# Group B of a hybrid encoder step: work by pairs of items instead of single items

## The chip, the cores and the metric

One Trainium2 chip, one core of it. The metric is the device time of one launch in microseconds, the median of several runs. The engines that matter here are TensorE (PE, with its weight loads as PEld), VectorE (DVE), ScalarE (ACT) and GpSimd (POOL); each works through its own list of instructions in order, and they are held together by semaphores alone.

## The reference

One step of a streaming encoder with two layers, batch 1, 1024 prompt frames and 64 new frames behind a cache of 256, model width 1024. Layer 0 has two groups of eight heads of width 64, A (chunk band attention) and B (stick breaking); layer 1 has latent and grouped-query attention; each layer has a ConvFFN. Only group B is touched:

```python
def stick_breaking(q, k, v, q_pos, k_pos):
    z = jnp.einsum('bqhd,bkhd->bhqk', q, k, ...) * (q.shape[-1] ** -0.5)
    vis = k_pos[None, :] < q_pos[:, None]
    log_beta = jnp.where(vis, jax.nn.log_sigmoid(z), NEG_INF)
    log_keep = jnp.where(vis, jax.nn.log_sigmoid(-z), 0.0)
    later = lax.cumsum(log_keep, axis=3, reverse=True) - log_keep
    w = jnp.exp(log_beta + later)
    return jnp.einsum('bhqk,bkhd->bqhd', w.astype(v.dtype), v)
```

So each weight is a "stick" sigmoid(z) times the product of all "keeps" sigmoid(-z) of the later visible keys.

## The kernel before

Activations lie with features on the partitions and frames along the free axis. Group B's eight heads go as four pairs of heads, one pass of a loop for each (`Attend.pairs`, `Sticks`). A pass has 26 **items**. An item is one tile of 128 queries (tile 8: the 64 new frames), one head of the two, and one stretch of at most 512 keys; tiles 0 to 3 have one stretch (128 to 512 keys), tiles 4 to 7 two, the later stretch first (128 to 512 wide, then 512), tile 8 one of 320. Items 2q and 2q+1 are the two heads of the same tile and stretch; they are called pair q here. `ends` maps the last item of a tile to the tile.

What happens to an item:
- TensorE: scores into one of four banks `ps4` (`pe_two_scores`, both heads at once; L1004, and L1011 adds the causal mask on a tile's last stretch).
- ScalarE: keep = sigmoid(-z) into `product(i)` (L1091) and stick = sigmoid(z) into `work(i)` (L1094). The stick of item i overwrites the buffer of item i-4 and so waits until that is turned.
- VectorE: a scan turns keeps into running products (L1131); in tiles with two stretches the last product is carried over (L1134); weight = stick times product (L1136).
- TensorE: the **turn**, transposes of the weights in blocks of 128 keys into `pst[r % 2]` (`pe_turn_item`, L1023).
- ScalarE (first item of a pair) or VectorE (second) reads the turned weights into SBUF (`read_item`, L766).
- TensorE: the **output** of a tile once its items are read, weights times values into `po` (`pe_out`, L1036); ScalarE copies `po` out (`sc_output`, L736).

Between these TensorE computes something else. In passes one to three it is the next pair's q, k and v: nine **results** n = 0..8 (q, k, v times three cuts of 384, 384 and 322 frames), each 8 k-steps of three matmuls (high and low parts of a float32 split), accumulated in the one bank `pot` (`pnext`; `Stream.products`, L304). Before, each result goes in three **portions** of 3, 3 and 2 k-steps, one per item. The first product of result n waits until result n-1 has left the bank. The copy out of the bank (`leave_result`, `Stream.leave`) is ScalarE's for even n (L341) and VectorE's for odd n (L342). ScalarE and GpSimd also split the next weights into high (L318) and low (L324) parts, at the items listed in `SPLITS`.

In the last pass the portions belong to the output projection instead: 18 results of 4 k-steps over items 1 to 25 (`results_at`), through the same bank (`OutProject.products`, L1259), each added to `x` by VectorE (L1293).

The order on every engine is written out by hand, as one loop over s with calls for items at fixed distances: at s, TensorE does scores of items s+2 and s+3 (even s), an output, one portion, the turn of item s-1; ScalarE a copy of a result, keep and stick of item s+2, the read of item s-2; VectorE a copy, a read, and scan plus weight of item s+1.

Of the kernel before, what the change touches and what calls it, by code (L numbers as in the profile page):

```python
# [11 lines left out]
ALU = mybir.AluOpType  # L12
ACT = mybir.ActivationFunctionType
# [7 lines left out]
KT = D_MODEL // P  # L21
# [27 lines left out]
class Norm:  # L49
# [16 lines left out]
    def scalar(self, e, before_high=None):  # L66

        m = self.mem
        for i, (c, k) in enumerate(self.items):
            a, b = self.cols[c]  # L70
            if i >= 4:
                e.wait_ge(self.summed, i - 3)
            if k == 0 and self.arrived:
                self.arrived(e, c)
            e.activation(m.sq[:, i % 4, 0:b - a], self.src(k, a, b), ACT.Square).then_inc(self.squared, 1)  # L75
            if k == self.tiles - 1 and c == 1:
                self.root(e, 0)
        if before_high:
            before_high(e)
        for c in range(len(self.cols)):  # L80
            if c:
                self.root(e, c)
            if self.split:
                self.highs(e, c)
# [17 lines left out]
    def tensor(self, e):  # L102
        m = self.mem
        for i, (c, k) in enumerate(self.items):
            a, b = self.cols[c]
            e.wait_ge(self.squared, i + 1)
            e.matmul(self.bank(c)[:, 0:b - a], m.ones[:, :], m.sq[:, i % 4, 0:b - a],  # L107
                     start=k == 0, stop=k == self.tiles - 1).then_inc(self.summed, 1)
# [119 lines left out]
class Stream:  # L228
# [96 lines left out]

    SPLITS = {2: 8, 5: 9, 8: 10, 11: 11, 14: 12, 18: 13}
    BY_TILE = {2: 8, 6: 9, 8: 10, 12: 11, 14: 12, 18: 13}
# [86 lines left out]
class Attend:  # L414
# [271 lines left out]
    def scalar(self, e, j, more):  # L686
# [6 lines left out]
        for step in range(-1, UNITS + 2):  # L693
            if kind == "A":
                self.sc_weights(e, j, step + 1)
            self.leave_next(e, "s", j, step, more)
            splits = Stream.BY_TILE if kind == "A" else Stream.SPLITS
            if more and not st.latent and step in splits:
# [230 lines left out]
class Sticks(Attend):  # L929
# [42 lines left out]
    def tensor(self, e, j, more):  # L972
        m, st = self.m, self.stream
        self.open(e, j)
        st.wait_left(e, j + self.p0, len(st.results))
        e.wait_ge(m.cache_in, (j + self.p0) * 32 + 32)
        st.wait_moved(e, j + self.p0)
        for s in range(-2, self.per + 3):
            if s % 2 == 0 and s + 2 < self.per:
                self.pe_two_scores(e, j, s + 2)  # L980
            if s == -2:
                self.pe_turn_v(e, j)
            if s - 3 in self.ends:
                self.pe_out(e, j, self.ends[s - 3], more)
            if more and -1 <= s < 26:
                n, part = divmod(s + 1, 3)
                st.products(e, j + self.p0 + 1, KT * n + (0, 3, 6)[part], KT * n + (3, 6, 8)[part])
            elif not more and 0 <= s < self.per:
                self.tail.products(e, 0, 4 * self.results_at(s), 4 * self.results_at(s + 1))
            if 0 <= s - 1 < self.per:  # L990
                self.pe_turn_item(e, j, s - 1)

    def pe_two_scores(self, e, j, i):

# [43 lines left out]
                              skip_group_check=True)  # L1038
        mm.then_inc(self.out, 1)

    SPLITS = {2: 8, 8: 9, 9: 10, 17: 11, 18: 12, 26: 13}

    def leave_result(self, e, who, j, s):

        st = self.stream
        n, part = divmod(s + 1, 3)
        if part == 0 and 1 <= n <= 9 and st.by[n - 1] == who:
            if st.results[n - 1][1] == "v":
                self.wait_v_free(e, j)
            st.leave(e, who, j + self.p0 + 1, n - 1)  # L1050

    def read_item(self, e, who, j, i, more):
        if 0 <= i < self.per and self.use_by[4 + i] == who:
# [4 lines left out]
    def scalar(self, e, j, more):  # L1058
        st = self.stream
        self.open(e, j)  # L1060
        if more:
            st.wait_moved(e, j + self.p0)
        for s in range(-2, self.per + 5):
            if more:
                self.leave_result(e, "s", j, s)
                if s in self.SPLITS:
                    st.split_high(e, j + self.p0, self.SPLITS[s])
            if more and s == self.per:
                e.wait_ge(self.scores, j * self.per + self.per)
                st.move_scalar(e, j + self.p0 + 1)  # L1070
            self.sc_sigmoids(e, j, s + 2)
            if s == -2:
                self.read_v(e, "s", j)
            self.read_item(e, "s", j, s - 2, more)
            if s - 4 in self.ends:
                self.sc_output(e, j, self.ends[s - 4])

    def size(self, i):
        t, h, a, b = self.items[i]
        return self.nq(2 * t), b - a  # L1080

    def sc_sigmoids(self, e, j, i):

        if i >= self.per:
            return
        m, (nq, w) = self.m, self.size(i)
        z = m.ps4[i % 4][0:nq, 0:w]
        e.wait_ge(self.scores, j * self.per + i + 1)
        if i >= 4:
            e.wait_ge(self.probs, j * self.per + i - 3)  # L1090
        e.activation(self.product(i)[0:nq, 512 - w:512], z, ACT.Sigmoid, scale=-1.0).then_inc(self.keep, 1)  # L1091
        if i >= 4:
            e.wait_ge(self.turned, j * len(self.uses) + 4 + i - 3)
        e.activation(self.work(i)[0:nq, 0:w], z, ACT.Sigmoid).then_inc(self.stick, 1)  # L1094

    def vector(self, e, j, more):
        m, st = self.m, self.stream
        self.open(e, j)
        if more:
            st.wait_moved(e, j + self.p0)  # L1100
        for i in (2, 3):
            e.memset(self.product(i)[:, 512:513], 1.0)
        for s in range(-2, self.per + 5):
            if more:
                self.leave_result(e, "v", j, s)
            elif 0 < s <= self.per:
                for n in range(self.results_at(s - 1), self.results_at(s)):
                    self.tail.leave(e, 0, n + 1)
            if more and s == self.per + 1:
                e.wait_ge(self.scores, j * self.per + self.per)  # L1110
                e.wait_ge(self.kv_out, j * 64 + 64)
                st.move_vector(e, j + self.p0 + 1)
            self.read_item(e, "v", j, s - 2, more)
            self.ve_product(e, j, s + 1)
            if s == -2:
                self.read_v(e, "v", j)

    def ve_product(self, e, j, i):

        if not 0 <= i < self.per:  # L1120
            return
        nq, w = self.size(i)
        t, h, a, b = self.items[i]
        all_kept, wk = self.product(i)[0:nq, :], self.work(i)[0:nq, 0:w]
        kept = all_kept[:, 512 - w:512]
        initial = 1.0
        if not self.last(i):
            e.wait_ge(self.carried, j * len(self.carries) + self.carries.index(i - 2) + 1)
            initial = all_kept[:, 512:513]
        e.wait_ge(self.keep, j * self.per + i + 1)  # L1130
        e.tensor_tensor_scan(kept[:, ::-1], kept[:, ::-1], kept[:, ::-1], initial, ALU.mult, ALU.min).then_inc(self.mid1, 1)  # L1131
        e.wait_ge(self.mid1, j * self.per + i + 1)
        if i in self.carries:
            e.tensor_copy(self.product(i + 2)[0:nq, 512:513], kept[:, 0:1]).then_inc(self.carried, 1)  # L1134
        e.wait_ge(self.stick, j * self.per + i + 1)
        e.tensor_tensor(wk, wk, all_kept[:, 512 - w + 1:513], ALU.mult).then_inc(self.probs, 1)  # L1136


def load_caches(e, m, io, p):
# [1105 lines left out]
```

## Time and profile before

| | us |
|---|---|
| runs of the kernel before | 3157.8, 3158.12, 3163.3 (median 3158.12) |
| profiled execution | 3163.8 |
| its span from first to last instruction | 3162.2 |
| group B, four passes | 383.0 to 695.3 of the span |

Busy over the whole span: TensorE 2954.5 us (93%), its weight loads 82%, VectorE 1760.9 (56%), ScalarE 864.7 (27%), GpSimd 674.6 (21%). The mean granted clock of TensorE is 0.97 of full speed.

In the rows further down a line of the timeline is: start in us from the span's start, duration, engine, source line, operation, output <- inputs, shapes, number of like instructions merged into the line, and in brackets the idle time before it with what ended it. Duration of a merged line is from its first start to its last end. Matmul records overlap, and their ends are modelled, so for TensorE the distance from one start to the next says more than durations.

### The profile page before, as it was taken

How to read it: one execution, taken by the hardware profiler on the slowest of the kernel's cores; microseconds unless marked ns; L12 is line 12 of the kernel's file. 1: busy time of each engine (PE TensorE's matmuls, PEld its weight loads, DVE VectorE, ACT ScalarE, POOL GpSimd, SP SyncE). 2: the span in 40 equal slices, each digit the busy share in tenths (PEclk: the TensorE clock that was granted, in tenths of full speed). 3: DMA queues.
4: the chain of work that ended last, by engine and by line, in shares of the span. 5: the costliest groups of instructions: out<-in, count | busy, mean ns of one | idle time of the engine just before them, and what ended most of it. 6: DMA issues, size and time to landing. Idle time of an engine off the chain costs nothing. (4 is left out here: it accounts for less than half of the span.)

```text
span 3162.2 us, 48853 instructions
## 1 busy us (share of the span) xinstructions
PE 2954.5 (93%) x17424; PEld 2587.5 (82%) x17424; DVE 1760.9 (56%) x3218; ACT 864.7 (27%) x1989; POOL 674.6 (21%) x377
## 2 busy tenths in 40 slices
PE   6999999998999999999989898988989999999996
PEld 5877877755999999999988755544579999999995
DVE  4344466753755555555655355656375555555565
ACT  3344444422211111111131143455141111111112
POOL 2111111101333232323231100000043323332230
PEclk8999999999999999999999999999999999999998
DMA  2111111001111111111011100001011111111111
GB/s 95 41 50 55 49 42 37 28 21 53 41 48 43 45 41 48 42 47 41 21 60 34 40 12 6 7 11 27 24 61 48 41 48 41 47 41 48 41 34 57
DMA packets 52800, 127.67 MB, mean 40 GB/s; under 512 B 11760, under 2 KB 19968, under 8 KB 52640
## 3 DMA queue, kind: packets, MB, share of 16 engines
q1 hardware_dynamic: 44160, 108.33, 10.7%
q0 software_dynamic: 5312, 16.80, 1.5%
q8 instruction: 128, 2.10, 0.3%
q10 hardware_dynamic: 3168, 0.18, 0.1%
q14 instruction: 32, 0.26, 0.0%
HBM read 111.52 MB, written 13.76 MB: 40 GB/s over the span
## 5 line engine op out<-in xcount | busy, mean ns | idle before, releaser
L1391 PE MATMUL ps<-hh,wh 128*128 128x384 f32 (+1 forms) x2096 | 690.0, 329 | 15.8 <-DVE hl L183 9.0
L1391 PE MATMUL ps<-hl,wh 128*128 128x384 f32 (+1 forms) x2096 | 688.9, 329 | 0.0
L1391 PE MATMUL ps<-hh,wl 128*128 128x384 f32 (+1 forms) x2096 | 688.3, 328 | 0.0
L1525 POOL TENSOR_TENSOR wl<-raw,wh 128x1024 fp32r<-128x1024 f32 x132 | 382.0, 2894 | 1014.9 <-ACT wh L1459 1014.9
L1391 PEld LDWEIGHTS ps<-hh,wh 128*128 128x128 f32 x2096 | 395.2, 189 | 20.2 <-DVE hl L183 10.9
L1391 PEld LDWEIGHTS ps<-hh,wl 128*128 128x128 f32 x2096 | 395.6, 189 | 0.0
L1391 PEld LDWEIGHTS ps<-hl,wh 128*128 128x128 f32 x2096 | 394.1, 188 | 0.4
L1459 ACT ACTIVATE wh<-raw 128x1024 fp32r<-128x1024 f32 x132 | 138.6, 1050 | 429.2 <-PE pot L1425 295.9
L1469 ACT ACTIVATE tail<-u 128x2 f32<-128x2 f32 x88 | 17.9, 203 | 713.2 <-DVE u L1579 713.2
L1597 DVE SCALAR_TENSOR_TENSOR gates<-u,par,gates 128x1090 f32<-128x1090 f32 x88 | 203.9, 2317 | 3.1
L1612 DVE TENSOR_TENSOR x<-pst,x 128x384 f32<-128x384 f32 (+1 forms) x264 | 139.5, 535 | 92.7 <-PE pst L1425 91.0
L1425 PE MATMUL pst<-gh,wh 128*128 128x322 f32 (+1 forms) x528 | 175.6, 333 | 14.5 <-DVE x L1612 14.5
L304 PE MATMUL pot<-hh_mix,wh_mix 128*128 128x384 f32 (+1 forms) x504 | 183.8, 365 | 4.4 <-DVE k_next L342 2.5
L1578 DVE TENSOR_TENSOR u<-ps,rms_ffn 128x256 f32<-128x256 f32 x88 | 37.4, 425 | 244.8 <-PE ps L1391 244.8
L1425 PE MATMUL pst<-gl,wh 128*128 128x322 f32 (+1 forms) x528 | 173.7, 329 | 0.0
L1425 PE MATMUL pst<-gh,wl 128*128 128x322 f32 (+1 forms) x528 | 173.4, 328 | 0.0
L304 PE MATMUL pot<-hh_mix,wl_mix 128*128 128x384 f32 (+1 forms) x504 | 168.8, 335 | 0.0
L304 PE MATMUL pot<-hl_mix,wh_mix 128*128 128x384 f32 (+1 forms) x504 | 168.7, 335 | 0.0
L1576 DVE TENSOR_TENSOR u<-ps,rms_ffn 128x384 f32<-128x384 f32 x176 | 96.7, 551 | 122.3 <-PE ps L1391 122.2
L324 POOL TENSOR_TENSOR wl_mix<-w,wh_mix 128x512 fp32r<-128x512 f32 x50 | 66.2, 1326 | 420.0 <-ACT wh_mix L318 420.0
L1259 PE MATMUL pot<-o,w 128*128 128x384 f32 (+1 forms) x336 | 130.7, 510 | 9.7 <-DVE x L1293 9.7
L1307 PE MATMUL ps<-o,w 128*128 128x384 f32 (+1 forms) x432 | 132.4, 468 | 1.0 <-ACT o L736 0.5
(315 smaller groups left out, 5918.6 us busy)
## 6 DMA issues: line engine op xcount, KB each, us to landing
raw<-in_ffn_w SPq DMA_DIRECT2D x132, 512.0 KB, 3.3
w<-in_w SPq DMA_DIRECT2D x64, 256.0 KB, 2.6
raw_mix<-in_w SPq DMA_DIRECT2D x12, 512.0 KB, 3.5
w<-in_w_out SPq DMA_DIRECT2D x16, 256.0 KB, 2.7
strip<-in_bias POOLq DMA_DIRECT2D x5, 640.0 KB, 4.5
x<-in_x SPq DMA_DIRECT2D x4, 768.0 KB, 9.3
out_y<-x SPq DMA_DIRECT2D x2, 1536.0 KB, 6.5
out_bv<-vt POOLq DMA_DIRECT2D x4, 512.0 KB, 3.0
```

The costliest lines, as they stand in the source:

```text
L304: mm = e.matmul(bank[:, 0:b - a], y[:, half % 3, at], x[:, k, a:b], start=start, stop=last and y is m.wl)
L324: e.tensor_tensor(m.wl[:, i % 3, :], m.w[:, i % 3, :], m.wh[:, i % 3, :].bitcast(F32), ALU.subtract).then_inc(self.low, 1)
L1259: mm = e.matmul(m.pnext[:, 0:b - a], m.w[:, self.slot(n // 3), k * P:(k + 1) * P], m.o[:, k, a:b], start=k == 0, stop=k == self.half - 1)
L1307: mm = e.matmul(m.ps[pb][:, off:off + b - a], m.w[:, self.slot(w), k * P:(k + 1) * P], m.o[:, self.half * (w // KT) + k, a:b], start=k == ...
L1391: mm = e.matmul(bank[:, 0:b - a], w[:, n % 3, k * P:(k + 1) * P], x[:, k, a:b], start=k == 0 and first, stop=k == KT - 1 and w is m.wl)
L1425: mm = e.matmul(bank[:, 0:b - a], w[:, n % 3, col:col + P], x[:, 2 * par + k, a:b], start=k == 0 and first, stop=k == 1 and w is m.wl)
L1459: e.activation(m.wh[:, s, :], m.raw[:, s, :], ACT.Copy).then_inc(self.high, 1)
L1525: e.tensor_tensor(m.wl[:, n % 3, :], m.raw[:, n % 3, :], m.wh[:, n % 3, :].bitcast(F32), ALU.subtract).then_inc(self.low, 1)
L1576: e.tensor_tensor(row[:, 2 + a:2 + b], bank[:, 0:b - a], rms[:, 0:b - a], ALU.mult).then_inc(self.left, 1)
L1578: e.tensor_tensor(row[:, 2 + a:2 + SEQ], bank[:, 0:SEQ - a], rms[:, 0:SEQ - a], ALU.mult)
L1597: e.scalar_tensor_tensor(out[:, :], row[:, 2:T + 2], w(2), out[:, :], ALU.mult, ALU.add).then_inc(self.conv, 1)
L1612: e.tensor_tensor(m.x[:, mt, a:b], bank[:, 0:b - a], m.x[:, mt, a:b], ALU.add).then_inc(self.banks_free, 1)
```

## The change

All engines go through group B by steps p of a pair instead of single items. At step p TensorE does the scores of pair p+1, the output of the tile that ended with pair p-2, one portion, and the turns of both items of pair p-1, one after the other. A portion in passes one to three is now a whole result (8 k-steps; steps -1, 0, 5, 10) or half of one, as `PORTIONS` lists; `LEFT` says at which step a finished result is copied out of the bank. In the last pass the portion of item 2p stands ahead of the two turns and that of item 2p+1 behind them. ScalarE's two sigmoids are taken apart (`sc_keep`, `sc_stick`): both keeps of a pair, the read of item 2p-2, both sticks, an output. VectorE's scan and weight are taken apart too (`ve_run`, `ve_weight`): a copy of a result, both scans, the read of item 2p-1, both weights; in the last pass the sum into `x` for item 2p stands between the read and the weights. Two weight splits are now made at one step where they stood at neighbouring items.

```diff
@@ -975,20 +975,33 @@
         st.wait_left(e, j + self.p0, len(st.results))
         e.wait_ge(m.cache_in, (j + self.p0) * 32 + 32)
         st.wait_moved(e, j + self.p0)
-        for s in range(-2, self.per + 3):
-            if s % 2 == 0 and s + 2 < self.per:
-                self.pe_two_scores(e, j, s + 2)
-            if s == -2:
+        for p in range(-1, self.per // 2 + 2):
+            if 2 * p + 2 < self.per:
+                self.pe_two_scores(e, j, 2 * p + 2)
+            if p == -1:
                 self.pe_turn_v(e, j)
-            if s - 3 in self.ends:
-                self.pe_out(e, j, self.ends[s - 3], more)
-            if more and -1 <= s < 26:
-                n, part = divmod(s + 1, 3)
-                st.products(e, j + self.p0 + 1, KT * n + (0, 3, 6)[part], KT * n + (3, 6, 8)[part])
-            elif not more and 0 <= s < self.per:
-                self.tail.products(e, 0, 4 * self.results_at(s), 4 * self.results_at(s + 1))
-            if 0 <= s - 1 < self.per:
-                self.pe_turn_item(e, j, s - 1)
+            if 2 * p - 3 in self.ends:
+                self.pe_out(e, j, self.ends[2 * p - 3], more)
+            if more:
+                for n, k0, k1 in self.PORTIONS.get(p, ()):
+                    st.products(e, j + self.p0 + 1, KT * n + k0, KT * n + k1)
+            else:
+                self.pe_tail(e, 2 * p)
+            if 0 < p <= self.per // 2:
+                self.pe_turn_item(e, j, 2 * p - 2)
+                self.pe_turn_item(e, j, 2 * p - 1)
+            if not more:
+                self.pe_tail(e, 2 * p + 1)
+
+    PORTIONS = {-1: ((0, 0, 8),), 0: ((1, 0, 8),), 1: ((2, 0, 4),), 2: ((2, 4, 8),), 3: ((3, 0, 4),), 4: ((3, 4, 8),),
+                5: ((4, 0, 8),), 6: ((5, 0, 4),), 7: ((5, 4, 8),), 8: ((6, 0, 4),), 9: ((6, 4, 8),), 10: ((7, 0, 8),),
+                11: ((8, 0, 4),), 12: ((8, 4, 8),)}
+    LEFT = {p + 1: n for p, portions in PORTIONS.items() for n, _, k1 in portions if k1 == KT}
+    SPLITS = {0: (8,), 3: (9, 10), 8: (11, 12), 13: (13,)}
+
+    def pe_tail(self, e, s):
+        if 0 <= s < self.per:
+            self.tail.products(e, 0, 4 * self.results_at(s), 4 * self.results_at(s + 1))
 
     def pe_two_scores(self, e, j, i):
 
@@ -1038,16 +1051,13 @@
                               skip_group_check=True)
         mm.then_inc(self.out, 1)
 
-    SPLITS = {2: 8, 8: 9, 9: 10, 17: 11, 18: 12, 26: 13}
-
-    def leave_result(self, e, who, j, s):
-
-        st = self.stream
-        n, part = divmod(s + 1, 3)
-        if part == 0 and 1 <= n <= 9 and st.by[n - 1] == who:
-            if st.results[n - 1][1] == "v":
+    def leave_result(self, e, who, j, p):
+
+        st, n = self.stream, self.LEFT.get(p)
+        if n is not None and st.by[n] == who:
+            if st.results[n][1] == "v":
                 self.wait_v_free(e, j)
-            st.leave(e, who, j + self.p0 + 1, n - 1)
+            st.leave(e, who, j + self.p0 + 1, n)
 
     def read_item(self, e, who, j, i, more):
         if 0 <= i < self.per and self.use_by[4 + i] == who:
@@ -1060,38 +1070,47 @@
         self.open(e, j)
         if more:
             st.wait_moved(e, j + self.p0)
-        for s in range(-2, self.per + 5):
+        for p in range(-1, self.per // 2 + 2):
             if more:
-                self.leave_result(e, "s", j, s)
-                if s in self.SPLITS:
-                    st.split_high(e, j + self.p0, self.SPLITS[s])
-            if more and s == self.per:
+                self.leave_result(e, "s", j, p)
+                for i in self.SPLITS.get(p, ()):
+                    st.split_high(e, j + self.p0, i)
+            if more and p == self.per // 2:
                 e.wait_ge(self.scores, j * self.per + self.per)
                 st.move_scalar(e, j + self.p0 + 1)
-            self.sc_sigmoids(e, j, s + 2)
-            if s == -2:
+            self.sc_keep(e, j, 2 * p + 2)
+            self.sc_keep(e, j, 2 * p + 3)
+            if p == -1:
                 self.read_v(e, "s", j)
-            self.read_item(e, "s", j, s - 2, more)
-            if s - 4 in self.ends:
-                self.sc_output(e, j, self.ends[s - 4])
+            self.read_item(e, "s", j, 2 * p - 2, more)
+            self.read_item(e, "s", j, 2 * p - 1, more)
+            self.sc_stick(e, j, 2 * p + 2)
+            self.sc_stick(e, j, 2 * p + 3)
+            if 2 * p - 3 in self.ends:
+                self.sc_output(e, j, self.ends[2 * p - 3])
 
     def size(self, i):
         t, h, a, b = self.items[i]
         return self.nq(2 * t), b - a
 
-    def sc_sigmoids(self, e, j, i):
+    def sc_keep(self, e, j, i):
 
         if i >= self.per:
             return
         m, (nq, w) = self.m, self.size(i)
-        z = m.ps4[i % 4][0:nq, 0:w]
         e.wait_ge(self.scores, j * self.per + i + 1)
         if i >= 4:
             e.wait_ge(self.probs, j * self.per + i - 3)
-        e.activation(self.product(i)[0:nq, 512 - w:512], z, ACT.Sigmoid, scale=-1.0).then_inc(self.keep, 1)
+        e.activation(self.product(i)[0:nq, 512 - w:512], m.ps4[i % 4][0:nq, 0:w], ACT.Sigmoid, scale=-1.0).then_inc(self.keep, 1)
+
+    def sc_stick(self, e, j, i):
+
+        if i >= self.per:
+            return
+        m, (nq, w) = self.m, self.size(i)
         if i >= 4:
             e.wait_ge(self.turned, j * len(self.uses) + 4 + i - 3)
-        e.activation(self.work(i)[0:nq, 0:w], z, ACT.Sigmoid).then_inc(self.stick, 1)
+        e.activation(self.work(i)[0:nq, 0:w], m.ps4[i % 4][0:nq, 0:w], ACT.Sigmoid).then_inc(self.stick, 1)
 
     def vector(self, e, j, more):
         m, st = self.m, self.stream
@@ -1100,28 +1119,37 @@
             st.wait_moved(e, j + self.p0)
         for i in (2, 3):
             e.memset(self.product(i)[:, 512:513], 1.0)
-        for s in range(-2, self.per + 5):
+        for p in range(-1, self.per // 2 + 2):
             if more:
-                self.leave_result(e, "v", j, s)
-            elif 0 < s <= self.per:
-                for n in range(self.results_at(s - 1), self.results_at(s)):
-                    self.tail.leave(e, 0, n + 1)
-            if more and s == self.per + 1:
+                self.leave_result(e, "v", j, p)
+            else:
+                self.ve_tail(e, 2 * p - 1)
+            if more and p == self.per // 2:
                 e.wait_ge(self.scores, j * self.per + self.per)
                 e.wait_ge(self.kv_out, j * 64 + 64)
                 st.move_vector(e, j + self.p0 + 1)
-            self.read_item(e, "v", j, s - 2, more)
-            self.ve_product(e, j, s + 1)
-            if s == -2:
+            if p == -1:
                 self.read_v(e, "v", j)
-
-    def ve_product(self, e, j, i):
-
-        if not 0 <= i < self.per:
+            self.ve_run(e, j, 2 * p + 2)
+            self.ve_run(e, j, 2 * p + 3)
+            self.read_item(e, "v", j, 2 * p - 2, more)
+            self.read_item(e, "v", j, 2 * p - 1, more)
+            if not more:
+                self.ve_tail(e, 2 * p)
+            self.ve_weight(e, j, 2 * p + 2)
+            self.ve_weight(e, j, 2 * p + 3)
+
+    def ve_tail(self, e, s):
+        if 0 <= s < self.per:
+            for n in range(self.results_at(s), self.results_at(s + 1)):
+                self.tail.leave(e, 0, n + 1)
+
+    def ve_run(self, e, j, i):
+
+        if i >= self.per:
             return
         nq, w = self.size(i)
-        t, h, a, b = self.items[i]
-        all_kept, wk = self.product(i)[0:nq, :], self.work(i)[0:nq, 0:w]
+        all_kept = self.product(i)[0:nq, :]
         kept = all_kept[:, 512 - w:512]
         initial = 1.0
         if not self.last(i):
@@ -1129,11 +1157,19 @@
             initial = all_kept[:, 512:513]
         e.wait_ge(self.keep, j * self.per + i + 1)
         e.tensor_tensor_scan(kept[:, ::-1], kept[:, ::-1], kept[:, ::-1], initial, ALU.mult, ALU.min).then_inc(self.mid1, 1)
+        if i in self.carries:
+            e.wait_ge(self.mid1, j * self.per + i + 1)
+            e.tensor_copy(self.product(i + 2)[0:nq, 512:513], kept[:, 0:1]).then_inc(self.carried, 1)
+
+    def ve_weight(self, e, j, i):
+
+        if i >= self.per:
+            return
+        nq, w = self.size(i)
+        wk = self.work(i)[0:nq, 0:w]
         e.wait_ge(self.mid1, j * self.per + i + 1)
-        if i in self.carries:
-            e.tensor_copy(self.product(i + 2)[0:nq, 512:513], kept[:, 0:1]).then_inc(self.carried, 1)
         e.wait_ge(self.stick, j * self.per + i + 1)
-        e.tensor_tensor(wk, wk, all_kept[:, 512 - w + 1:513], ALU.mult).then_inc(self.probs, 1)
+        e.tensor_tensor(wk, wk, self.product(i)[0:nq, 512 - w + 1:513], ALU.mult).then_inc(self.probs, 1)
 
 
 def load_caches(e, m, io, p):
```

## Rows read from the trace of the kernel before

**Rows 1.** Windows, passes one, four: length, busy PE, PEld, DVE, ACT, POOL, PEclk, DMA.

```profile
383.00:459.60 76.60, 73.14 (x533) 59.30 (x533) 50.46 (x84) 36.80 (x90) 11.63 (x12) 0.98 0.13 43
...
611.20:695.30 84.10, 80.09 (x459) 49.09 (x459) 54.45 (x96) 30.05 (x77) 2.17 (x4) 1.00 0.11 33
```

**Rows 2.** Timeline of PE: a turn between two portions.

```profile
410.10 0.60 PE L1023 MATMUL pst<-ident,wk 128*128 128x128 f32 x4
410.46 0.42 PE L304 MATMUL pot<-hh_mix,wh_mix 128*128 128x384 f32 x1
410.72 0.34 PE L304 MATMUL pot<-hl_mix,wh_mix 128*128 128x384 f32 x1
```

**Rows 3.** Timeline of PE and DVE: a result copied out before the next begins.

```profile
399.46 0.38 PE L1023 MATMUL pst<-ident,wk 128*128 128x128 f32 x2
399.66 0.56 DVE L342 TENSOR_SCALAR q_next<-pot 128x384 f32<-128x384 f32 x1 [1.50 <-PE pot L304]
...
400.27 0.42 PE L304 MATMUL pot<-hh_mix,wh_mix 128*128 128x322 f32 x1 [0.43 <-DVE q_next L342]
```

**Rows 4.** Timeline of PE, last pass: a turn, scores, an output.

```profile
633.54 0.60 PE L1023 MATMUL pst<-ident,wk 128*128 128x128 f32 x4
634.07 1.13 PE L1004 MATMUL ps<-k,q 64*128 64x512 f32 x4
635.12 0.32 PE L1036 MATMUL po<-pt,vtok 128*64 128x128 f32 x1
```

**Rows 5.** Timeline of ACT, second pass: output, stick, read, copy of a result.

```profile
488.01 0.27 ACT L736 ACTIVATE o<-po 128x128 f32 x1
...
496.84 0.59 ACT L1094 ACTIVATE wk<-ps 128x512 f32<-128x512 f32 x1
497.32 0.61 ACT L766 ACTIVATE pt<-pst 128x512 f32<-128x512 f32 x1
...
499.62 0.49 ACT L341 ACTIVATE k_next<-pot 128x384 f32<-128x384 f32 x1 [0.46 <-PE pot L304]
```

**Rows 6.** Timeline of DVE, second pass: read, scan, weight, scan.

```profile
498.57 0.69 DVE L766 COPY o<-pst 128x512 f32<-128x512 f32 x1 [3.22 <-PE pst L1023]
499.18 1.28 DVE L1131 TENSOR_TENSOR_SCAN strip<-strip 128x512 f32<-128x512 f32 x1
500.49 0.69 DVE L1136 TENSOR_TENSOR wk<-wk,strip 128x512 f32<-128x512 f32 x1
501.10 1.28 DVE L1131 TENSOR_TENSOR_SCAN strip<-strip 128x512 f32<-128x512 f32 x1
```

**Rows 7.** Timeline of PE, first pass: scores to next product, three places.

```profile
402.13 0.49 PE L1004 MATMUL ps<-k,q 64*128 64x128 f32 x4
...
403.36 0.41 PE L304 MATMUL pot<-hh_mix,wh_mix 128*128 128x322 f32 x1
...
412.33 0.70 PE L1004 MATMUL ps<-k,q 64*128 64x256 f32 x4
...
414.21 0.44 PE L304 MATMUL pot<-hh_mix,wh_mix 128*128 128x384 f32 x1
...
445.50 0.76 PE L1004 MATMUL ps<-k,q 64*64 64x320 f32 x4
...
447.91 0.44 PE L304 MATMUL pot<-hh_mix,wh_mix 128*128 128x384 f32 x1
```

**Rows 8.** Timeline of PE, first pass: the last tile's output.

```profile
457.70 0.24 PE L1036 MATMUL po<-pt,vtok 128*64 128x64 f32 x1 [0.57 <-DVE o L766]
```

**Rows 9.** Timeline of PE, last pass: a result behind a turn.

```profile
643.56 0.27 PE L1023 MATMUL pst<-ident,wk 128*128 128x128 f32 x1
644.37 0.59 PE L1259 MATMUL pot<-o,w 128*128 128x384 f32 x1 [0.54 <-DVE x L1293]
```

**Rows 10.** Timeline, second pass: a scan on DVE beside a split on POOL.

```profile
508.89 2.38 DVE L1131 TENSOR_TENSOR_SCAN strip<-strip 128x512 f32<-128x512 f32 x1
...
510.39 1.95 POOL L324 TENSOR_TENSOR wl_mix<-w,wh_mix 128x512 fp32r<-128x512 f32 x1 [0.20 <-ACT wh_mix L318]
```

## Prediction, written before the changed kernel was run

> **What bounds the kernel now.** I read first the busy times by stage. Group B is four passes of one loop: three that compute the next pair's projections between their turns, and a last one that computes the output projection instead. In the first pass TensorE is busy 73.1 of 76.6 us, VectorE 50.5, ScalarE 36.8 [rows 1]; the two passes after it take 76.7 and 74.9 us, the last 84.1. So TensorE sets the pace, and an edit is worth what it takes from or adds to TensorE's line of starts. Second I read that line in order of time, by the distance from one start to the next, because matmul records overlap. Two costs other than matmuls could be in it.
>
> *Switching.* Between portions, a turn of four transposes lasts 0.36 us from its start to the next product, and that first product is followed 0.26 us later, where a running portion has 0.175 [rows 2]. Four transposes ahead of scores last 0.53 us [rows 4]. A transpose inside a group costs 0.11 (from the record of 0.60: three steps of 0.11 and a last one of 0.27), so n transposes cost 0.11n - 0.08 ahead of products and 0.11n + 0.09 ahead of scores.
>
> *Waiting for the projection bank.* All nine results of a pass go through one bank, `pot`. Where one result ends and only a turn stands before the next, TensorE waits for VectorE to empty it: 0.81 us go by where two transposes need 0.14, so 0.67 is lost; the copy itself has 0.56 [rows 3]. There are four such places in each pass (results 1, 3, 5, 7), losing 0.67, 0.78, 0.53 and 0.45: 2.43 us. In the last pass six of 0.45 to 0.78, 3.66 us together; one is shown [rows 9]. These, about 11 us in all, are nearly everything that a reorder of group B could win.
>
> **The change part by part.** I count in steps p: at step p TensorE does scores of pair p+1, the output of a tile whose last pair is p-2, one portion, and the turns of pair p-1.
>
> *Fewer switches.* For a pair of 512-wide items before: 0.09 (longer first product) + 0.36 + 0.09 + 0.53 = 1.07. After: 0.09 + (0.11 x 8 + 0.09) = 1.06. Nothing to speak of: about 0.02 us a pair, 0.3 a pass. Transposes already flow into products at nearly the price of transposes alone. The records could hide a sequencer cost, so I keep as bounds 0 and 0.17 us a pair (0.53 less 0.36, the dearest difference between the two ends of a turn): 0 to 2.2 us a pass; I take 0.3, what the starts add up to.
>
> *A later emptying of the bank.* This decides. Before, the copy of a finished result stood first in its engine's order, ahead of anything tied to the turn behind it. After, a result that ends in step p is copied first thing in step p+1, and in both programs the end of step p stands before that: ScalarE reads item 2p-2, then makes two sticks (each waits for a turn of step p, since it overwrites the tile just turned), then the output; VectorE reads item 2p-1, then multiplies two weights (each waits for a stick). So the copy is queued behind a chain that begins only when the turns end, and the next result's first product waits for it. Let S be the start of the scores after the turns. The last transpose's record ends at S + 0.07 [rows 4], the first item's four 0.44 earlier. ScalarE: read from S - 0.33, next instruction 0.48 on, sticks at S + 0.15 and S + 0.63, the latter done at S + 1.23; output of 0.27 to S + 1.38; copy of 0.49 and 0.05 for the semaphore: S + 1.9 [rows 5]. VectorE: read from S + 0.11, 0.61 on; first weight at S + 0.80 behind the first stick, second at 1.41, copy at 2.02, 0.56 long [rows 3, 6]: S + 2.6. Against that stands the cover on TensorE, scores and output. The six starts with turns ahead of them, in each of three passes:
> - result 3, step 3, ScalarE: 1.9 against 1.23 [rows 7]: 0.7
> - result 4, step 5, VectorE: 2.6 against 1.88 [rows 7]: 0.75
> - result 5, step 6, ScalarE, narrow tiles 1.5; cover is scores alone, 1.05 [rows 4]: 0.5
> - result 6, step 8, VectorE, 384- and 256-wide tiles 2.25, against 1.05: 1.2
> - result 7, step 10, ScalarE: 1.9 against 1.05: 0.85
> - result 8, step 11, VectorE: 2.6 against 2.41 [rows 7]: 0.2
>
> Together 4.2 us. Results 1 and 2 start before any turn and wait for nothing. The bounds of the sum are 0 (each copy ready under the cover) and 6 x 2.6 = 15.6 (no cover); I take the chain.
> The Trainium skill (Perfetto Trace Analysis, Optimizing Tensor Performance, Matmuls) wants independent matmul groups to rotate through PSUM banks so that emptying one overlaps the next; here is one bank, and the wait in [rows 3] agrees. By that rule alone each of eight starts would pay a whole copy and semaphore, 0.61, and the sum would be 4.9.
>
> *Outputs.* The output of a tile now follows the turns of its last pair with only scores between; VectorE's read ends at S + 0.11 + 0.69, so scores of 1.05 cover it. At step 13 there are no scores: the output of tile 7 waits 0.85; the kernel's last tile shows the same wait now, 0.57 after a narrow read [rows 8]. At step 11 the short scores leave 0.1. Step 8 has two weight splits for GpSimd under two 512-wide runs; a run there took 2.38 us where others take 1.28 [rows 6, 10], which makes the next read late by some 0.4. Sum 1.35.
>
> A pass: 4.2 + 1.35 - 2.43 - 0.3 = **+2.8 us**, three passes +8.5.
>
> *The last pass.* Step p now computes the portion of item 2p, both turns, then the portion of item 2p+1. Where both have a result (p = 2, 5, 7, 10, 12) the second waits until VectorE has read the second turn and only then copied. From the group's start G with 8 transposes the read begins at G + 1.08, copy at G + 1.69, bank free at G + 2.30, against G + 0.80 for the turns alone: 1.5, twice; 256-wide pairs 1.2, twice; the 128-wide 1.1: 6.5 together. At step 12 there are neither scores nor output, so the portion of item 24 follows that of item 23 bare: 0.8, the distance seen in [rows 9]. With 0.1 at step 11: 7.4 - 3.66 - 0.3 = **+3.4 us**.
>
> *At nothing.* Turns at step p need weights that VectorE finished at about S + 2.0 of the step before; scores need sticks from a step earlier; weight splits come a step before their products. A step is 5 us or longer, VectorE's work in a wide one about 5 (0.61 + 1.22 + 0.6 + 2 x 1.28 [rows 6]), so its cover is thin; if it goes, TensorE waits at the next output. The DMA queue (SP) waits only for the splits, GpSimd's order is unchanged. The start and end of a pass (drain, caches, moves) stay.
>
> **Sum.** +8.5 + 3.4 = +12 us. The profiled execution took 3163.8 us and would take 3175.8; the runs shown before lie in two bands, 3158 and 3163, and the median is 3158.1, so I forecast **3170**.
>
> **The rivals.**
> (a) *The waits only change place.* If the engines run ahead so that half the new waits disappear, a pass pays 2.8 against 2.4 and the last pass 3.7 against 3.7: about 3159, no change. For it: ScalarE and VectorE have a third or more of their time free [rows 1]. Against: the chain starts with the turn, so free time earlier doesn't shorten it.
> (b) *Faster: larger groups win.* If scores and output cover every copy and a pair saves 0.17 us, 11 + 52 x 0.17 = 20 at the very best; with the small saving, 3158 - 11 - 1 = 3146. It decides the other way from the point where a copy is issued ahead of the sticks and weights; in the diff it isn't.
> (c) *Dearer: VectorE becomes the bound in the wide steps.* Runs beside GpSimd took 1.1 us longer [rows 10]; two to four such runs a pass, their cover gone, add 2 to 3 us a pass: 3178. The Trainium skill (GPSIMD Engine Reference, Specifications) says that GpSimd and VectorE share their SBUF interfaces when an instruction has two SBUF inputs; the scan of [rows 10] agrees. For it: step 8 puts two splits together. Against: before had them in neighbouring items too, without a wait on TensorE.
> (d) *It doesn't do what it says:* transposes of both items may still run as two groups. Then 0.3 us a pass are missing; it joins the forecast.
>
> **How the numbers follow.** Forecast with (d) 0.60 (own range 3163 to 3178), (a) 0.17, (b) 0.10, (c) 0.13. The range leaves out (b) and little above: 3156 to 3184. About 0.2% (6.3 us) is what a measurement of this kernel can tell from no change: 3151.8 to 3164.4 is the same. (b) gives faster 0.10; (a) with the low edge of the forecast gives same 0.22; slower 0.68.
>
> **What would show it.** In the profile after: in each of three passes some six waits of the first product of a result, for VectorE's and ScalarE's copies, where there were four for VectorE alone; a pass of about 79 us instead of 76; the last pass near 87.5, with waits for the copy into `x` above 5 us; an output waiting at the end of each pass. Transposes of eight with 0.11 from one to the next show the switch's price. I am wrong if first products start straight after the output, or if scores or turns wait for VectorE instead.

## The result: 0.4% slower, and the profile after

The kernel before took 3162.4 us (median of six runs, 3157.8 to 3164.8), the changed one 3174.4 us (six runs, 3170.9 to 3176.9): a ratio of 1.004, 95% interval 1.003 to 1.005. The forecast was +12 us; the medians are 12.0 us apart.

The four passes of group B after the change, each from its first scores to the next pass's, stand beside those of [rows 1]. The columns are the stretch, its length, the busy time of PE, PEld, DVE, ACT and POOL with counts, PE's granted clock, the DMA share and GB/s:

```profile
377.89:457.39 79.50, 72.43 (x531) 59.58 (x532) 51.30 (x84) 35.06 (x90) 12.13 (x12) 0.98 0.13 41
457.39:536.96 79.57, 72.46 (x532) 59.51 (x532) 51.30 (x84) 35.06 (x90) 12.12 (x12) 0.98 0.12 37
536.96:614.85 77.89, 71.21 (x531) 58.47 (x531) 51.22 (x82) 35.06 (x90) 12.12 (x12) 1.00 0.09 31
614.85:703.72 88.87, 80.08 (x459) 48.67 (x460) 53.18 (x96) 29.42 (x77) 2.17 (x4) 1.00 0.10 31
```

The three passes with projections grew by 2.9, 2.8 and 3.0 us, while TensorE's busy time fell by 0.7 in the first: what was added is waiting. The last grew by 4.8. Together 13.5 us. The two profiled executions differ by 8.2 only (3172.0 against 3163.8), because in the changed one group B begins 5.1 us earlier, after code that the change doesn't touch; the last section returns to that.

What TensorE waited for in group B, before and then after (engine, tile and line <- releaser: us in all, times, longest):

```profile
PE pot L304 <- DVE k_next L342: 2.5, 6, 0.5
PE pot L1259 <- DVE x L1293: 2.2, 6, 0.5
```

```profile
PE pot L1295 <- DVE x L1329: 6.3, 6, 1.3
PE po L1049 <- ACT o L736: 5.8, 7, 0.9
...
PE po L1049 <- DVE o L766: 4.4, 6, 0.8
PE pot L304 <- DVE k_next L342: 3.7, 3, 1.2
PE pot L304 <- ACT vt L341: 2.2, 3, 0.7
...
PE pot L304 <- ACT k_next L341: 0.9, 3, 0.3
```

`pot L304` and `pot L1295` (L1259 before) are first products of a result that wait for the copy of the one before, as expected now for ScalarE (L341) as well as VectorE (L342). The second line after the change was not expected: seven outputs wait for L736, ScalarE's copy of the *previous* output. Over the whole of group B the view's waits grew by 2.4 us for results, by 4.1 for sums into `x`, and by 8.5 for outputs (2.5 before, 11.0 after).

The dearest single wait for a result in the first three passes is at step 8 (timeline: start, duration, engine, line, what, count, and in brackets the idle time before it):

```profile
424.10 0.31 PE L304 MATMUL pot<-hh_mix,wl_mix 128*128 128x322 f32 x1
424.24 0.60 PE L1036 MATMUL pst<-ident,wk 128*128 128x128 f32 x4
424.77 1.13 PE L1017 MATMUL ps<-k,q 64*128 64x512 f32 x4
424.88 0.42 DVE L766 COPY o<-pst 128x256 f32<-128x256 f32 x1 [0.53 <-PE pst L1036]
424.94 0.87 ACT L1113 ACTIVATE wk<-ps 128x384 f32<-128x384 f32 x2
425.53 1.03 DVE L1172 TENSOR_TENSOR wk<-wk,products 128x384 f32<-128x384 f32 x2 [0.22 <-ACT wk L1113]
426.47 0.55 DVE L342 COPY k_next<-pot 128x256 f32<-128x256 f32 x2
427.15 0.43 PE L304 MATMUL pot<-hh_mix,wh_mix 128*128 128x384 f32 x1 [1.25 <-DVE k_next L342]
```

The result's last product ends at 424.41 by the record, while the turns run. Its copy starts only at 426.47, behind the read of the turned weights and two weights, which in turn need two sticks of ScalarE. From the scores to the first product 2.38 us pass, of which the scores fill 1.06.

### The profile page after: what moved, and what is told of

The parts are those of the page before. It is cut to its first block and busy times, and to the rows that moved or that the text cites. A ratio compares the mean times of both kernels' runs of the same rounds, so it can differ in the third digit from the quotient of the medians.

```text
span 3170.5 us, 48858 instructions
## 1 busy us (share of the span) xinstructions
PE 2949.5 (93%) x17424; PEld 2584.4 (82%) x17424; DVE 1763.2 (56%) x3218; ACT 859.0 (27%) x1989; POOL 675.7 (21%) x377
## 5 line engine op out<-in xcount | busy, mean ns | idle before, releaser
L1461 PE MATMUL pst<-gh,wh 128*128 128x322 f32 (+1 forms) x528 | 175.6, 333 | 14.5 <-DVE x L1648 14.5
L304 PE MATMUL pot<-hh_mix,wh_mix 128*128 128x384 f32 (+1 forms) x504 | 179.7, 357 | 6.9 <-DVE k_next L342 3.7
L304 PE MATMUL pot<-hh_mix,wl_mix 128*128 128x384 f32 (+1 forms) x504 | 168.2, 334 | 0.0
L304 PE MATMUL pot<-hl_mix,wh_mix 128*128 128x384 f32 (+1 forms) x504 | 168.0, 333 | 0.0
L766 ACT ACTIVATE pt<-pst 128x128 f32<-128x128 f32 (+4 forms) x216 | 87.3, 414 | 266.3 <-PE pst L665 136.5
L1295 PE MATMUL pot<-o,w 128*128 128x384 f32 (+1 forms) x336 | 130.6, 510 | 13.9 <-DVE x L1329 13.8
```

Of the source, the lines that this page charges most:

```text
L304: mm = e.matmul(bank[:, 0:b - a], y[:, half % 3, at], x[:, k, a:b], start=start, stop=last and y is m.wl)
L766: return e.activation(dst, src, ACT.Copy) if who == "s" else e.tensor_copy(dst, src)
L1295: mm = e.matmul(m.pnext[:, 0:b - a], m.w[:, self.slot(n // 3), k * P:(k + 1) * P], m.o[:, k, a:b], start=k == 0, stop=k == self.half - 1)
L1461: mm = e.matmul(bank[:, 0:b - a], w[:, n % 3, col:col + P], x[:, 2 * par + k, a:b], start=k == 0 and first, stop=k == 1 and w is m.wl)
```

## The experiments

The theory: grouping saves nothing on TensorE, and the loss is the place of the copies in their engines' order. A copy of a result (or of an output, or a sum into `x`) stands behind work that depends on the turns just made, so TensorE waits for a chain that it has itself begun. Rivals: a switch between products and transposes has a price of its own, so that grouping does win and something else costs more (b); VectorE has become the bound of the wide steps, beside two splits at one step (c).

Medians in us, ratio to the kernel before over rounds in which both ran (95% interval), and times from the profile. The two medians of the kernel before belong to the rounds of e1 to e4 and of e5 to e8; "after" is the result above. "Rest" is a pass from its 384-wide scores to its end. The way there is left out: in the same code it takes 12.1 us at a mean granted clock of 1.00 (after, pass 3), 13.1 at 0.87 (after, pass 1) and 14.5 at 0.78 (e8, pass 3), and 6.1 to 8.9 in the last pass.

| | median | ratio | passes 1, 2, 3, last | rest of pass 1, of the last |
|---|---|---|---|---|
| before | 3160.4, 3161.7 | 1 | 76.6, 76.8, 74.9, 84.1 | (other order), 77.85 |
| after | 3174.4 | 1.0040 [1.003, 1.005] | 79.5, 79.6, 77.9, 88.9 | 66.36, 82.76 |
| e1 copies early | 3172.4 | 1.0036 [1.0023, 1.0049] | 79.3, 78.5, 77.8, 88.9 | 65.36, 82.77 |
| e2 outputs early | 3173.1 | 1.0039 [1.0025, 1.0052] | 78.6, 78.6, 78.0, 88.4 | 65.50, 82.27 |
| e3 sums early | 3170.2 | 1.0032 [1.0021, 1.0042] | 79.5, 79.6, 77.9, 84.3 | 66.37, 78.23 |
| e4 all three | 3163.2 | 1.0007 [0.9998, 1.0016] | 77.1, 75.9, 76.6, 86.5 | 63.93, 77.57 |
| e5 and splits apart | 3159.2 | 0.9993 [0.9984, 1.0002] | 75.4, 75.3, 74.7, 83.9 | 62.30, 77.74 |
| e6 and portions moved | 3157.0 | 0.9985 [0.9976, 0.9994] | 75.6, 74.8, 73.1, 85.1 | 61.66, 77.73 |
| e7 e4, turns apart | 3162.8 | 1.0008 [0.9998, 1.0017] | 77.3, 76.2, 75.5, 86.5 | 64.15, 77.58 |
| e8 splits apart alone | 3176.9 | 1.0052 [1.0037, 1.0068] | 79.4, 79.4, 80.0, 88.9 | 66.30, 82.77 |

### e1: copies of results ahead of the reads

```diff
-    LEFT = {p + 1: n for p, portions in ...}
+    LEFT = {p: n for p, portions in ...}
 # ScalarE: the copy from the top of the step to behind both keeps, ahead of read_item
 # VectorE: the copy from the top of the step to behind both ve_run, ahead of read_item
```

> The changed kernel, but a finished result is copied out of its bank right after the keeps (ScalarE) or the scans (VectorE) of the step in which it ends, ahead of the reads, sticks and weights. Theory (the copy is late because it stands behind the chain that starts with the turns): the waits of first products at steps 6, 8, 10 and 11 (0.38, 1.32, 0.8, 0.26 us by starts) go, those at steps 3 and 5, where the output waits for ScalarE's copy of the output before it, stay; a pass of 76.8 us instead of 79.5, the last pass unchanged, about 3166 us. Rival A (larger groups on TensorE or the shape of the portions cost the time): passes stay within 1 us of 79.5, about 3174. Rival B (VectorE is the bound in wide steps): the waits move to outputs and turns, passes 78 to 79.5.

The waits of `pot L304` are gone, all nine, yet the rest of a pass fell by 1.0 only, where the theory wanted 2.7. As rival B expected, the time turns up elsewhere: one step later, as GpSimd, VectorE and TensorE around step 8 show:

```profile
430.82 3.44 POOL L324 TENSOR_TENSOR wl_mix<-w,wh_mix 128x512 fp32r<-128x512 f32 x2 [23.34 <-ACT wh_mix L318]
...
431.78 3.56 DVE L1160 TENSOR_TENSOR_SCAN strip<-strip 128x512 f32<-128x512 f32 x2 [0.98 <-ACT strip L1105]
435.27 0.66 DVE L766 COPY o<-pst 128x512 f32<-128x512 f32 x1
...
436.02 0.29 PE L1049 MATMUL po<-pt,vtok 128*64 128x128 f32 x1 [1.42 <-issue]
```

Two scans, begun late behind two splits on ScalarE and run beside two on GpSimd, take 3.56 us; the read of the second turn follows at 435.27, and the output, which needs it, starts right behind that read. The view names no releaser for the 1.42 us ("issue"); that it is the read follows from these times. In the changed kernel the wait at step 8 had given VectorE this time. Per pass: 0.30, 1.25 and 0.72 of waits gone and step 11's 0.25, 1.42 come, 0.1 more at step 3: about 1.0.

### e2: output copies ahead of the reads

```diff
 # ScalarE: sc_output from the end of the step to behind both keeps, ahead of read_item
```

> The changed kernel, but ScalarE copies an output right after the keeps of its step, ahead of the read and the sticks. Theory (the output of a tile waits for the copy of the output before it, which stands behind the same chain): the waits of outputs for ScalarE's copy, 0.95 at step 3 and 0.73 at step 5 in each of three passes and 0.70 in the last, go; at steps 3 and 5 the result's own wait of about 0.45 and 0.75 shows in their place, and steps 6 and 10 get 0.2 shorter: 0.6 to 1.0 us a pass, 0.8 in the last, about 3171 us. Rival (those output waits only stand in front of a wait that is as long): no difference, 3174.

No output waits for L736 any more. The rest of a pass fell by 0.86, as expected; the last pass fell by 0.5, where 0.8 was expected. The median shows 1.3 of these 3 us, within its interval. The waits for results are now dearer, since the late output no longer covers them: 8.6 us in twelve places, where after has 6.8 in nine.

### e3: sums into x ahead of the read

```diff
-            self.read_item(e, "v", j, 2 * p - 2, more)
-            self.read_item(e, "v", j, 2 * p - 1, more)
             if not more:
                 self.ve_tail(e, 2 * p)
+            self.read_item(e, "v", j, 2 * p - 2, more)
+            self.read_item(e, "v", j, 2 * p - 1, more)
```

> The changed kernel, but in the last pass VectorE adds the result of item 2p into x ahead of its read, not behind it. Theory: the five waits between the turns and the second result of a step shrink from 1.3, 1.15, 1.3, 1.55 and 1.55 us to 0.3, 0.5, 0.3, 0 and 0; the last pass takes 83.2 us instead of 88.9, the other three stay at 79.5: about 3168.7 us. Rival A (larger groups): no difference. Rival B (VectorE is full): under 2 us.

Passes one to three are as they were, and the last takes 84.3 instead of 88.9. Its line in the waits:

```profile
PE pot L1295 <- DVE x L1329: 1.9, 5, 0.6
```

From 6.3 to 1.9. The last pass is 4.5 us shorter, where 5.7 was expected. By starts the five waits behind turns are now 0.55, 0.67, 0.45, 0.55 and 0.07, not 0.3, 0.5, 0.3, 0 and 0: about the 1.1 that is missing. At step 10, where 0 was expected, VectorE was still in its scans when the result was complete. The wait of 0.65 at item 24 stays as in the changed kernel.

### e4: all three

> All three orders together: results copied early, outputs copied early, sums early. Theory: what is left of the pairwise kernel is its grouping without its waits. A pass loses the 4.56 us at steps 3, 5, 6, 8, 10 and 11: about 75.0 us, below the 76.7 of the kernel before, since no result waits for a copy; the last pass 82.4 against 84.1 before; about 3154 us, 8 below before. Rival A (the grouping itself costs): above the kernel before, 3165 or more. Rival B (VectorE full): between, 3160 to 3168.

Level with the kernel before, where a gain was expected; the time lies in the range of rival B. In its waits the outputs stand out:

```profile
PE po L1049 <- issue: 5.5, 6, 1.3
```

Six outputs, 0.57 at step 4 and 1.27 at step 9 in each pass. Both follow a step with two splits. The sum agrees: 0.95, 0.73, 2.27, 0.25 and 0.1 gone, 1.84 come, 2.4 a pass, as measured (66.36 to 63.93). A lower clock at its start cost the last pass 2.8 us; the rest of that pass is 77.57.

### e5: splits at different steps as well

```diff
-    SPLITS = {0: (8,), 3: (9, 10), 8: (11, 12), 13: (13,)}
+    SPLITS = {0: (8,), 3: (9,), 4: (10,), 8: (11,), 11: (12,), 13: (13,)}
```

> All three early orders, and the weight splits that stood two to a step (at steps 3 and 8) each at a step of their own (3, 4, 8, 11). Theory C (with the copies early, the next thing late at steps 4 and 9 is VectorE's read: its two scans run beside two splits on GpSimd and start behind two on ScalarE, 3.56 us for both scans where 2.5 is usual): the waits of the outputs at steps 4 and 9, 0.57 and 1.27 us, fall to under 0.2; 1.6 us a pass less than with the early orders alone, 4.9 in all, about 3158 us. Rival (VectorE is full at these steps whatever GpSimd does): under 0.5 us a pass, 3162.

The line of e4 becomes

```profile
PE po L1049 <- issue: 1.2, 4, 0.3
```

and a pass is 1.6 us shorter. What was late behind early copies was VectorE's read, behind its scans. The two scans of step 8 in e4, then in e5:

```profile
430.78 3.57 DVE L1160 TENSOR_TENSOR_SCAN strip<-strip 128x512 f32<-128x512 f32 x2 [0.81 <-ACT strip L1105]
```

```profile
429.55 3.11 DVE L1160 TENSOR_TENSOR_SCAN strip<-strip 128x512 f32<-128x512 f32 x2 [0.29 <-ACT strip L1105]
```

The output's wait behind them fell from 1.27 to 0.29. Of these 0.98 us, 0.52 are VectorE's wait for keeps, which stood behind ScalarE's second split, and 0.46 the shorter scans with one split less on GpSimd. VectorE was not full here: it stood idle 0.81 us.

### e6: and two portions moved to the end of the pass

```diff
-  10: ((7, 0, 8),), 11: ((8, 0, 4),), 12: ((8, 4, 8),)
+  10: ((7, 0, 4),), 11: ((7, 4, 8),), 12: ((8, 0, 4),), 13: ((8, 4, 8),)
 # at step 13 the portion stands ahead of the output
```

> The same, and the last three portions one step later (result 7 in two halves at steps 10 and 11, result 8 at 12 and 13), the one of step 13 ahead of the output of tile 7. Theory: the wait of that output for VectorE's read, 0.83 us a pass, is covered by the portion: 0.8 us a pass, 2.5 in all below the spread kernel, about 3155.5 us. Rival: the copy of result 8 becomes the last thing of a pass and the next pass starts as much later: no difference.

0.15% faster than before, interval 0.06 to 0.24%: the one version clearly faster than both kernels. The output of tile 7 no longer waits 0.83 in an empty step; what stays is

```profile
PE po L1051 <- ACT pt L766: 2.3, 3, 0.8
...
PE pot L1298 <- DVE x L1332: 1.9, 5, 0.7
PE po L1051 <- issue: 1.9, 7, 0.3
```

the last tile's read (0.77 a pass), the last pass's sums, and short waits at outputs. The gain in the rest of a pass is 0.64, where 0.8 was expected; the waits account for 0.35 of it, and the other 0.29 is not explained.

### e7: what a switch costs

```diff
 # on top of e4, passes one to three, steps with a portion and turns:
-  products(k0, k1); turns of both items
+  products(k0, mid); turn of the first item; products(mid, k1); turn of the second
```

> All three early orders, but TensorE's portion is cut in two and the turn of item 2p-2 stands between the halves: per pass 13 turns and 13 portions more, 39 in the three passes, the last pass as with the early orders. The step's other work is unchanged. Theory (transposes flow into products at nearly their own price, 0.02 us a pair): within 1 us of the early orders, 3162 to 3164, and less if ScalarE's earlier read and sticks help. Rival (each additional switch costs 0.17 to 0.2 us, which the pairwise order saves): 39 x 0.17 = 7 us more, about 3170.

Twelve more excursions from products to transposes and back in each pass (not thirteen: step 13 has turns but no portion) cost 0.22, 0.27 and 0.20 us in the rest of the three passes: 0.02 each. By the dear price it would have been 2. No shorter wait hides it: against e4 the output waits at steps 4 and 9 changed by +0.15 and -0.10. A one-block turn in the middle of a portion:

```profile
414.43 0.34 PE L304 MATMUL pot<-hh_mix,wl_mix 128*128 128x384 f32 x1
414.60 0.27 PE L1041 MATMUL pst<-ident,wk 128*128 128x128 f32 x1
414.63 0.42 PE L304 MATMUL pot<-hh_mix,wh_mix 128*128 128x384 f32 x1
414.89 0.34 PE L304 MATMUL pot<-hl_mix,wh_mix 128*128 128x384 f32 x1
```

The product starts 0.03 after the transpose and is 0.26 from the next one, where the running distance is 0.17: transposes flow through.

### e8: splits at different steps alone

> The changed kernel with the splits one to a step and nothing else. Theory: beside the late copies the splits cost little, since the wait for result 6's copy at step 8 gives VectorE the time: 0.2 us a pass at step 9, and the copies behind a shorter split at steps 3 and 8 don't move; 3173 to 3174 us. Rival (the dearer case of the prediction: GpSimd beside VectorE's scans was the cost of the change): 1 to 3 us a pass, 3165 to 3171.

The waits are those of the changed kernel:

```profile
PE po L1049 <- ACT o L736: 5.7, 7, 0.9
...
PE pot L304 <- DVE k_next L342: 3.8, 3, 1.3
```

and the rest of a pass moved by 0.06. (The third pass's 80.0 has a start of 14.5 us, at the lower clock.) So two splits at one step are not what the change cost. They are the next thing that costs once the copies are early (e4 to e5, 1.6 a pass). A delay that costs nothing under one wait costs its length once that wait is gone.

## Why the prediction was right, point by point

**Switching** came out as read. The eight transposes ahead of scores took the 0.97 that was worked out:

```profile
407.48 1.04 PE L1036 MATMUL pst<-ident,wk 128*128 128x128 f32 x8
408.45 0.70 PE L1017 MATMUL ps<-k,q 64*128 64x256 f32 x4
```

They do run as one group, so (d) falls, and e7 puts the price at 0.02, the value taken, near the low bound. With that the 20 us of (b) fall too: even with every copy early, the splits apart and portions moved, the gain is 4.7 us. How much of that is due to grouping is not shown, since the single-item order was not run with its own waits taken out.

**Late copies** are the right mechanism in the right size; e1 shows that the waits go with the place of the copy. From the start of the scores to the first product, less the cover (what TensorE does meanwhile):

| step | loss predicted | measured |
|---|---|---|
| 3 | 0.7 | 1.0 (2.24 less 1.23) |
| 5 | 0.75 | 0.8 |
| 6 | 0.5 | 0.4 |
| 8 | 1.2 | 1.3 (2.38 less 1.06) |
| 10 | 0.85 | 0.8 |
| 11 | 0.2 | 0.25 |
| outputs at 9 and 13 | 0.4, 0.85 | 0.2, 0.83 |

Sum 5.6, against 5.55 (with 0.1 at step 11's output). The prediction's other estimate, a whole copy of 0.61 for each result, does not hold: here they range from 0.25 to 1.3, by what stands in front of the copy. The Trainium skill (Perfetto Trace Analysis, Optimizing Tensor Performance, Matmuls) asks for independent matmul groups to rotate through PSUM banks, so that emptying one overlaps the next group. No run here has a second bank for the results.

**The step that missed** a wait is *Outputs*. At steps 3 and 5 the loss had the right size for another reason:

```profile
398.21 0.49 PE L1017 MATMUL ps<-k,q 64*128 64x128 f32 x4
...
399.86 0.29 PE L1049 MATMUL po<-pt,vtok 128*64 128x128 f32 x1 [0.95 <-ACT o L736]
400.45 0.44 PE L304 MATMUL pot<-hh_mix,wh_mix 128*128 128x384 f32 x1
...
398.38 1.08 ACT L1113 ACTIVATE wk<-ps 128x512 f32<-128x512 f32 x2
399.33 0.30 ACT L736 ACTIVATE o<-po 128x128 f32 x1
399.49 0.47 ACT L341 ACTIVATE q_next<-pot 128x322 f32<-128x322 f32 x1
```

The output, not the product, waits: `po` is one bank as well, and its previous content leaves it behind two sticks (399.33). Behind that the result's copy is ready in time (step 3 is shown). That the size came out right at these two steps is in part luck. The prediction placed this ScalarE copy in its chain (0.27 of the S + 1.9) but didn't ask who waits for it. e2 takes it away, and the result's copy then shows as the wait that it hid.

**The last pass** was mis-sized by 1.4 us, 4.8 instead of 3.4. Five waits behind a turn cost 1.3, 1.15, 1.3, 1.55 and 1.55, 6.85 together where 6.5 was reckoned, item 24's portion 0.8 by starts, as reckoned, and the output wait at step 5, 0.7, wasn't in the sum. Nor did the 0.3 of fewer switches show. One of the five places, TensorE and then VectorE (VectorE's first row, a pair of scans with no split beside it, is from the step before and serves the last section):

```profile
648.27 0.38 PE L1036 MATMUL pst<-ident,wk 128*128 128x128 f32 x2
649.56 2.85 PE L1295 MATMUL pot<-o,w 128*128 128x384 f32 x8 [0.92 <-DVE x L1329]
...
639.70 2.46 DVE L1159 TENSOR_TENSOR_SCAN strip<-strip 128x512 f32<-128x512 f32 x2 [1.20 <-ACT strip L1104]
...
648.75 0.29 DVE L766 COPY k_next<-pst 128x128 f32<-128x128 f32 x1 [1.77 <-PE pst L1036]
648.96 0.55 DVE L1329 TENSOR_TENSOR x<-pot,x 128x384 f32<-128x384 f32 x1
```

1.29 us for two transposes: VectorE reads the turn first, which the product doesn't need, and empties the bank second. e3 exchanges the two and gets 4.5 us back.

**Rivals (a) and (c).** (a) fell: the waits did not shrink by half, since their chain starts with the turn. (c) fell as the change's cost (e8). Half of it is real once the copies are early: at step 8 slower scans account for 0.46 of 0.98 us, the rest is ScalarE's second split, which (c) didn't name (e5).

**The total.** The 12.0 us between the medians meet the forecast better than the trace does, with 13.5 in group B against 11.9; with unchanged code that varies by 5 us from one execution to the next, that is chance. The time itself is 4.4 above the 3170 because of the base: the median was 3158.1 of three runs then and is 3162.4 of six now.

## What to carry to other kernels

An instruction that empties a single buffer belongs, in its engine's order, ahead of everything that depends on the waiting engine's next group; behind such work it costs the chain's length less what covers it (here up to 1.3 us a result), however idle the engine. Before grouping work to save switches, read their price as the distance from start to start: here it was 0.02 us, and the grouped order put the copies behind longer chains. And before removing a wait, look at who used it: the 1.4 us of an output in e1 had been hidden under it.

## What the runs showed of the hardware

**Scan beside split.** Two 512-wide scans took 3.56 us beside GpSimd's splits and 2.46 without (the rows of e1 and of the last pass above): 45% more, where [rows 10] had shown it for one. The Trainium skill (GPSIMD Engine Reference, Specifications) says that GpSimd shares its SBUF interfaces with VectorE, in contention with VectorE's instructions that have two SBUF inputs. The trace agrees: the scan has two.

**The clock differs between executions in the same code.** The stretch from 50 to 100 us, which no kernel here changes, before and then after:

```profile
50.00:100.00 50.00, 41.49 (x207) 39.28 (x207) 14.11 (x29) 13.07 (x27) 12.93 (x15) 0.81 0.13 40
```

```profile
50.00:100.00 50.00, 42.12 (x230) 39.53 (x230) 15.69 (x39) 13.64 (x30) 13.30 (x16) 0.92 0.14 45
```

230 matmuls instead of 207 in the same 50 us, at a mean granted clock of 0.92 instead of 0.81 (1.00 is 2.4 GHz, 0.50 is 1.2). The same VectorE instructions run 1.1 us ahead at 58 us and 5.9 at 114 us; group B begins 5.1 us earlier. The two bands of the prediction were three runs: the 27 runs of the kernel before beside e5 to e8 fill the stretch from 3157.1 to 3165.6 us. In them time goes with the mean granted clock of the whole run. The 11 at 0.974 or more took 3157.1 to 3160.1 us, the 9 at 0.972 or less 3161.7 to 3165.6. So the base alone matters as much as any step of the sum.

It happens inside group B as well. The start of the last pass in e4:

```profile
612.00:613.00 1.00, 0.68 (x7) 0.56 (x8) 0.07 (x2) 0.22 (x1) 0.05 (x1) 0.93 0.00 0
613.00:614.00 1.00, 1.00 (x7) 1.00 (x6) 0.00 (x0) 0.47 (x3) 1.00 (x2) 0.50 0.00 0
...
619.00:620.00 1.00, 1.00 (x3) 0.53 (x3) 0.77 (x3) 0.00 (x0) 0.00 (x0) 0.66 0.00 0
620.00:621.00 1.00, 1.00 (x4) 0.39 (x3) 0.00 (x0) 0.00 (x0) 0.00 (x0) 1.00 0.00 0
```

From 612.9 to 619.7 us the granted clock was 0.50, 1.2 GHz instead of 2.4. It fell in a microsecond in which TensorE was busy for 0.68, and it rose while TensorE was busy throughout. The same stretch of the changed kernel, later by 2.5 us, stayed at 1.00 though TensorE was busy for only 0.39 and 0.47 us of the two ahead of it. The same eight products took 3.99 us and 2.80:

```profile
617.29 3.99 PE L1296 MATMUL pot<-o,w 128*128 128x384 f32 x8
```

```profile
618.23 2.80 PE L1295 MATMUL pot<-o,w 128*128 128x384 f32 x8
```

What decides between the two was not tried. For a pass it is worth up to 2.8 us, more than any edit here in a pass with projections, so the edits were compared by the rest of the pass.
